# norm_pre in the rows of the first weight slot, six small constants in three transfers, the first x pieces ahead of the K slots

**Trace summary.** One profiled execution on the slowest core, in us unless ns is written; L12 is line 12 of the kernel. 1 busy time (PEld: TensorE's weight loads), 2 busy tenths in 40 slices (PEclk: granted clock), 3 DMA queues, 4 the chain that ended last, 5 costly groups with the idle time before them and its releaser, 6 DMA issues.

```text
span 361.8 us, 5419 instructions; the slowest of 8 cores (355.7 to 361.8 us)
## 1 busy us (share of the span) xinstructions
PE 336.7 (93%) x2028; PEld 296.3 (82%) x2028; DVE 245.6 (68%) x449; ACT 211.1 (58%) x395; POOL 0.2 (0%) x4
## 2 busy tenths in 40 slices
...
GB/s 172 305 302 318 215 157 203 226 244 235 92 152 262 77 2 0 183 95 147 188 89 0 24 180 95 183 132 60 93 111 29 265 107 210 303 241 301 296 182 59
DMA packets 29578, 59.13 MB, mean 163 GB/s; under 512 B 3904, under 2 KB 4544, under 8 KB 29552
## 3 DMA queue, kind: packets, MB, share of 16 engines
...
## 4 chain that ended last, share of the span: by engine, by line
PE 58%; DMA 8%; DVE 6%; ACT 2%; issue 1%; SPq 0%; ACTq 0%
PE pj L621 15%; PE pj L622 15%; PE pj L623 15%; DMA w_raw<-w 6%; PE tp L632 4%; PE pv L815 3%; DMA x_own<-x_tok 2%; PE sc L791 2%; PE sc L790 2%; DVE w_l L1068 1%; ACT e_sb L941 1%; ACT w_h L822 1%; PE sc L621 1%; DVE e_sb L1157 1%; PE pj L632 0%
## 5 line engine op out<-in xcount | busy, mean ns | idle before, releaser
L1068 DVE TENSOR_TENSOR w_l<-w_raw,w_h 128x512 fp32r<-128x512 f32 (+1 forms) x152 | 99.7, 687 | 40.2 <-ACT w_h L822 39.4
L822 ACT ACTIVATE w_h<-w_raw 128x512 fp32r<-128x512 f32 (+1 forms) x152 | 89.4, 625 | 47.9 <-DMA w_raw<-w 47.1
L621 PE MATMUL pj<-w_h,x_hl 128*128 128x256 f32 (+2 forms) x264 | 81.2, 308 | 5.5 <-DVE x_hl L1077 4.1
L623 PE MATMUL pj<-w_h,x_hl 128*128 128x256 f32 (+2 forms) x264 | 79.1, 300 | 0.0
L622 PE MATMUL pj<-w_l,x_hl 128*128 128x256 f32 (+2 forms) x264 | 79.1, 299 | 0.0
L621 PEld LDWEIGHTS pj<-w_h,x_hl 128*128 128x128 f32 x264 | 51.1, 194 | 8.0 <-DVE w_l L1068 5.4
L622 PEld LDWEIGHTS pj<-w_l,x_hl 128*128 128x128 f32 x264 | 51.1, 194 | 1.3 <-issue 0.2
L623 PEld LDWEIGHTS pj<-w_h,x_hl 128*128 128x128 f32 x264 | 51.0, 193 | 1.3
L621 PE MATMUL pj<-x_hl,w_h 128*128 128x512 f32 x120 | 47.9, 399 | 0.0
L622 PE MATMUL pj<-x_hl,w_h 128*128 128x512 f32 x120 | 46.8, 390 | 0.0
L623 PE MATMUL pj<-x_hl,w_l 128*128 128x512 f32 x120 | 46.8, 390 | 0.0
...
## 6 DMA issues: line engine op xcount, KB each, us to landing
w_raw<-w SPq DMA_DIRECT2D x148, 256.0 KB, 4.6
...
x_raw<-xq SPq DMA_DIRECT2D x4, 512.0 KB, 10.8
...
```

The lines of the kernel that those rows point to most:

```text
L621: pe.matmul(dst, a_h, b_h, start=start, stop=False)
L623: return pe.matmul(dst, a_l, b_h, start=False, stop=stop)
L822: return act.activation(dst, src, ACT.Copy, scale=scale)
L1068: dve.tensor_tensor(slot_at(w_l, m), slot_at(w_raw, m), f32(slot_at(w_h, m)), ALU.subtract).then_inc(w_lo, 1)
```

**Starting point.**

- median of 3 runs: 364.13 us (363.98 to 366.12)
- profiled execution: 363.6 us, span of its slowest core 361.8 us (cores 355.7 to 361.8)
- TensorE busy: 336.7 us, 93% of the span
- VectorE, ScalarE busy: 245.6 us (68%), 211.1 us (58%)
- TensorE, first 10 us of the span: 5.25 us busy
- TensorE, 10 to 20, 20 to 30, 30 to 40 us: 9.51, 10.00, 10.00 us busy
- mean busy share of the DMA engines, the same three stretches: 0.99, 0.91, 1.02
- issue to landing: `gpre`, `ident`, `tri_f`, `valid_sb`: 2.8, 11.4, 10.8, 3.4 us

**Task.**

```python
def rms_norm(x, g):
    y = x * lax.rsqrt(jnp.mean(x * x, axis=-1, keepdims=True) + EPS)
    return y * g

# x (1, 1024, 1024), w_in (1024, 6160): q, k, v, z_attn, f_logit, u_pool, z_pool
hn = rms_norm(h, norm_pre)
q, k, v, z_attn, f_logit, u_pool, z_pool = jnp.split(hn @ w_in, SPLIT_POINTS, axis=-1)
log_f = jax.nn.log_sigmoid(f_logit + b_f)
attn = forgetting_attention(q, k, v, log_f)        # 16 heads of 64, causal, softmax
attn = attn * jax.nn.silu(z_attn)
pool = multi_scale_pool(u_pool, w_pool, pool_scale) * jax.nn.silu(z_pool)
mix = jnp.concatenate([attn, pool], axis=-1) @ w_out
h = h + rms_norm(mix, norm_post)
h = h + jax.nn.sigmoid(h @ w_pg) * (p @ w_pe)
```

**Patch.** norm_pre travels in the first 8 columns of the transfer of slot 0. `tri` takes `b_f` along, and `ident` takes `pool_scale`; these two stay where the six were. `ramp` and `halo` become one transfer, which is issued at `masks`, after the second spread. In the script slot 0 comes first, then x pieces 0 and 1, and then slots 10 and 2. The wait for the two bf16 constants is now written at the first scores.

```diff
 ORDER = """
-xload0.0 gload l0 s0 l10 l2 xsplit0.0 xsplit0.1 xload0.1 l3 s3 l1 s1 xsplit0.2 xsplit0.3 xsplit0.4 xload0.2 s2
+l0 xload0.0 s0 xsplit0.0 xload0.1 l10 l2 xsplit0.1 l3 s3 l1 s1 xsplit0.2 xsplit0.3 xsplit0.4 xload0.2 s2 xload0.3
...
-    w0 = dram("w0", [V0_SLOTS, P, 2 * WIDE])
+    w0_g = dram("w0_g", [P, KB + 2 * WIDE])
+    w0 = dram("w0", [V0_SLOTS - 1, P, 2 * WIDE])
...
-    g_pre = dram("g_pre", [P, KB])
-    p_scale = dram("p_scale", [P, KB])
-    b_f = dram("b_f", [1, HEADS])
+    ident_scale = dram("ident_scale", [P, P + KB])
+    tri_b_f = dram("tri_b_f", [P, P + HEADS])
...
-    ramp = dram("ramp", [P, GROUPS, PAD])
-    halo = dram("halo", [P, PAD])
-    ident_in = dram("ident_in", [P, P])
-    tri_in = dram("tri_in", [P, P])
+    ramp_halo = dram("ramp_halo", [P, (GROUPS + 1) * PAD])
...
-        w0_raw, w0_l, o = pair_at("w0", [P, V0_SLOTS, 2 * WIDE], o)
+        w0_in_raw, w0_in_low, o = pair_at("w0", [P, KB + V0_SLOTS * 2 * WIDE], o)
+        gpre, first_in = w0_in_raw[:, 0:KB], w0_in_raw[:, 0:KB + 2 * WIDE]
+        w0_raw, w0_l = [t[:, KB:KB + V0_SLOTS * 2 * WIDE].rearrange("p (n c) -> p n c", n=V0_SLOTS) for t in (w0_in_raw, w0_in_low)]
...
-        SMALLS = 6
+        SMALLS = 2
...
                     n = SLOT_KEYS[m][2]
-                    sp.dma_start(w0_raw[:, n], w0[n]).then_inc(w0_in[n], 16)
+                    if n == 0:
+                        sp.dma_start(first_in, w0_g).then_inc(w0_in[n], 16)
+                    else:
+                        sp.dma_start(w0_raw[:, n], w0[n - 1]).then_inc(w0_in[n], 16)
                     return
...
-                elif e[0] == "gload":
-                    sp.dma_start(gpre[:], g_pre).then_inc(g_in, 16)
                 elif e[0] == "smalls":
-                    sp.dma_start(bf_sb[:], b_f.broadcast_to([P, HEADS])).then_inc(small_in, 16)
-                    sp.dma_start(ramp_sb[:], ramp).then_inc(small_in, 16)
-                    sp.dma_start(halo_sb[:], halo).then_inc(small_in, 16)
-                    sp.dma_start(pscale[:], p_scale).then_inc(small_in, 16)
-                    sp.dma_start(ident[:], ident_in).then_inc(small_in, 16)
-                    sp.dma_start(tri_f[:], tri_in).then_inc(small_in, 16)
+                    sp.dma_start(tri_bf[:], tri_b_f).then_inc(small_in, 16)
+                    sp.dma_start(ident_pscale[:], ident_scale).then_inc(small_in, 16)
                 elif e[0] == "masks":
                     sp.wait_ge(spread_done, XPARTS)
+                    sp.dma_start(ramp_halo_sb[:], ramp_halo).then_inc(ramp_in, 16)
                     sp.dma_start(valid_sb[:], valid.broadcast_to([HEADS, S])).then_inc(f_in, 16)
...
                     if n == 0:
+                        pe.wait_ge(consts, 3)
                         for b in SCORE_BANKS:
...
                     if j == 0 and k == 0:
-                        act.wait_ge(g_in, 16)
+                        act.wait_ge(w0_in[0], 16)
...
                 elif e[0] == "halo":
 
-                    dve.wait_ge(small_in, 16 * SMALLS)
+                    dve.wait_ge(ramp_in, 16)
                     dve.wait_ge(rinvb_done, XPARTS)
```

More of the change, by code:

```diff
@@ L116 @@
-g0.0:1 g0.0:2 g0.0:3 g0.0:4 g0.0:5 g0.0:6 g0.0:7 g0.0! g1.0:0 pe0.0! g1.0:1 g1.0:2 g1.0:3 g1.0:4 g1.0:5 g1.0:6
-g1.0:7 g1.0! g2.0:0 g2.0:1 g2.0:2 g2.0:3 g2.0:4 g2.0:5 g2.0:6 g2.0:7 pe1.0! g2.0!
+l0 xload0.0 s0 xsplit0.0 xload0.1 l10 l2 xsplit0.1 l3 s3 l1 s1 xsplit0.2 xsplit0.3 xsplit0.4 xload0.2 s2 xload0.3
+xsplit0.5 xload0.4 xload0.5 xsplit0.6 xsplit0.7 l4 s4 xload0.6 xload0.7 xload1.0 square0 l5 s5 v0.0:0 v0.1:0 v0.2:0
+v0.3:0 tload0 tload1 s10 tload2 tload3 smalls k0.0:0 square1 l7 k0.0:1 k0.0:2 square2 xsplit1.0 xsplit1.1 square3
@@ new lines @@
+rinv0 s7 v0.0:1 v0.1:1 v0.2:1 v0.3:1 v0.0:2 v0.1:2 xload1.1 l8 v0.2:2 v0.3:2 v0.0:3 v0.0! v0.1:3 v0.1! k0.0:3
+xload1.2 xload1.3 v0.2:3 l6 xsplit1.2 xsplit1.3 xsplit1.4 xsplit1.5 v0.3:3 v0.4:0 v0.5:0 v0.2! spread0 xsplit1.6
+v0.6:0 v0.7:0 v0.4:1 consts tload4 tload5 tload6 tload7 v0.5:1 v0.6:1 v0.7:1 xsplit1.7 v0.4:2 v0.5:2 v0.6:2 v0.7:2
+v0.4:3 square4 k0.0! s6 square5 square6 square7 s8 rinv1 k0.1:0 k0.1:1 v0.3! l9 s9 q0.0:0 v0.4! v0.5:3 v0.5! v0.6:3
+v0.6! v0.7:3 v0.7! l12 s12 halo l11 q0.0:1 spread1 l13 l14 k0.1:2 s13 s11 f_act k0.1:3 k0.1! s14 masks l15 s15 f_log
@@ new lines @@
+q0.0:2 q0.0:3 q0.0:4 q0.0:5 q0.0:6 l19 s19 l18 s18 l17 s17 l16 s16 l20 s20 q0.0:7 l21 u0.0:0 u0.0:1 u0.0:2 f_sum
+u0.0:3 s21 f_turn q0.0! u0.0! l22 u0.1:0 u0.1:1 u0.1:2 u0.1:3 u1.0:0 l24 s22 u0.1! u1.0:1 l25 u1.0:2 s24 l23 u1.0:3
+l27 unorm0 s23 s25 s27 slide0.0 l26 s26 u1.1:0 u1.1:1 pool0 u1.1:2 u1.1:3 q1.0:0 q1.0:1 q1.0:2 q1.0:3 cstore l29
+qt0.0:0 s29 l28 plsplit0 s28 l31 l30 s31 u1.0! s30 u1.1! l32 unorm1 s32 q1.0:4 q1.0:5 q1.0:6 q1.0:7 slide1.0 q1.0!
+l34 s34 slide1.1 l33 s33 u2.0:0 u2.0:1 qt1.0:0 u2.0:2 pool1 u2.0:3 l35 s35 plsplit1 l37 s37 u2.0! u2.1:0 l42 u2.1:1
@@ new lines @@
+u2.1:2 u2.1:3 u2.1! l36 s36 l38 unorm2 l39 s38 lin0.0:0 slide2.0 slide2.1 slide2.2 s39 l44 pool2 u3.0:0 u3.0:1
+u3.0:2 l41 s42 s41 plsplit2 l40 s40 lin0.0:1 lin0.0! u3.0:3 u3.1:0 u3.0! u3.1:1 u3.1:2 u3.1:3 u3.1! unorm3 slide3.0
+slide3.1 slide3.2 slide3.3 s44 pool3 qt0.0! l43 plsplit3 l46 s43 qt1.0! l49 s46 l45 s45 lin1.0:0 k1.0:0 s49 k1.0:1
+k1.0:2 k1.0:3 k1.1:0 lin1.0:1 k1.1:1 lin1.0! scores0 z0.0:0 shift0 l48 cload0 s48 l47 s47 l51 k1.1:2 exp0 k1.1:3
+z0.0:1 z0.0:2 k1.0! s51 l50 s50 cload1 turn0 turned0 l52 s52 scores1 shift1 l54 s54 l53 s53 z0.0:3 z0.0:4 z0.0:5
@@ new lines @@
+exp1 values0 z0.0:6 z0.0:7 k1.1! collect0 l55 s55 v1.0:0 v1.0:1 v1.0:2 v1.0:3 v1.0:4 l56 turn1 turned1 l61 scores2
+shift2 s56 l57 s57 v1.0:5 v1.0:6 v1.0:7 values1 z0.0! v1.0! collect1 v1.1:0 v1.1:1 v1.1:2 s61 l58 exp2 cload2 v1.1:3
+turn2 cload3 v1.1:4 scores3 shift3 exp3 s58 v1.1:5 v1.1:6 v1.1:7 v1.2:0 v1.2:1 v1.2:2 k2.0:0 k2.0:1 v1.2:3 k2.0:2
+k2.0:3 turned2 values2 collect2 k2.0! v1.1! turn3 v1.2:4 v1.2:5 v1.2:6 v1.2:7 v1.3:0 v1.3:1 l63 v1.2! s63 v1.3:2
+v1.3:3 v1.3:4 l59 v1.3:5 turned3 v1.3:6 zs0 v1.3:7 l62 s62 l64 k2.1:0 k2.1:1 cload4 k2.1:2 l60 s59 k2.1:3 k3.0:0
@@ new lines @@
+v1.3! l67 k2.1! k3.0:1 cload5 s60 s64 z1.0:0 scores4 zt0.0:0 shift4 exp4 values3 collect3 z1.0:1 k3.0:2 z1.0:2 turn4
+zt0.0! turned4 l66 k3.0:3 l68 k3.1:0 k3.0! s67 k3.1:1 s66 k3.1:2 l65 s65 k3.1:3 k3.1! z1.0:3 s68 l71 scores5 values4
+shift5 exp5 l69 collect4 z1.0:4 s69 z1.0:5 v2.0:0 v2.0:1 z1.0:6 z1.0:7 s71 l70 turn5 s70 scores6 l72 s72 z1.0!
+v2.0:2 v2.0:3 v2.0:4 v2.0:5 turned5 values5 v2.0:6 l73 cload6 shift6 exp6 v2.0:7 v2.1:0 turn6 turned6 l78 cload7
+v2.1:1 v2.1:2 v2.1:3 scores7 v2.1:4 v2.0! s73 k4.0:0 k4.0:1 k4.0:2 k4.0:3 v2.1:5 v2.1:6 v2.1:7 l75 s75 values6
@@ new lines @@
+v2.2:0 v2.2:1 v2.2:2 v2.2:3 v2.2:4 shift7 exp7 collect5 collect6 k4.0! v2.2:5 v2.2:6 v2.2:7 v2.3:0 v2.3:1 l74 v2.3:2
+v2.3:3 l77 v2.1! s74 v2.2! v2.3:4 v2.3:5 v2.3:6 v2.3:7 k4.1:0 turn7 turned7 cload8 s77 k4.1:1 k4.1:2 l76 s78 k4.1:3
+k4.1! k5.0:0 k5.0:1 l79 k5.0:2 s76 scores8 shift8 exp8 k5.0:3 zp0.0:0 k5.0! values7 l81 s81 l80 s79 zs1 k5.1:0
+k5.1:1 k5.1:2 l83 zp0.0:1 zp0.0:2 zp0.0:3 zp0.0:4 turn8 s80 v2.3! cload9 l82 collect7 k5.1:3 l84 s82 turned8 s83 l86
+values8 k5.1! l85 zp0.0:5 scores9 s84 zp0.0:6 shift9 l89 s89 v3.0:0 v3.0:1 v3.0:2 v3.0:3 l87 s86 l94 scores10 s85
@@ new lines @@
+exp9 turn9 s87 turned9 collect8 v3.0:4 v3.0:5 v3.0:6 v3.0:7 values9 shift10 v3.1:0 zp0.0:7 zp0.0! scores11 shift11
+v3.1:1 cload10 v3.1:2 v3.1:3 v3.1:4 v3.1:5 v3.1:6 v3.1:7 exp10 exp11 turn10 l88 s88 v3.2:0 v3.2:1 v3.2:2 v3.0! v3.1!
+v3.2:3 v3.2:4 v3.2:5 v3.2:6 v3.2:7 collect9 cload11 cload12 l91 v3.3:0 v3.3:1 v3.3:2 v3.3:3 v3.3:4 v3.3:5 v3.3:6
+v3.3:7 l90 s91 s94 l93 turn11 turned10 v3.2! values10 collect10 turned11 v3.3! l95 zs2 s95 pt0.0:0 pt0.0! s90 k6.0:0
+k6.0:1 k6.0:2 values11 l92 k6.0:3 k6.1:0 k6.0! k6.1:1 s92 k6.1:2 k6.1:3 zt1.0:0 collect11 s93 k6.1! zp1.0:0 zp1.0:1
@@ new lines @@
+zp1.0:2 zp1.0:3 l98 l96 s98 s96 zt2.0:0 zt1.0! l97 s97 zt2.0! l99 zp1.0:4 zp1.0:5 scores12 shift12 zp1.0:6 zp1.0:7
+l102 s102 k7.0:0 k7.0:1 zp1.0! l101 l105 s99 s105 exp12 gated0.4 l100 s100 scores13 shift13 turn12 gated4.6 k7.0:2
+k7.0:3 k7.0! k7.1:0 turned12 l106 pt1.0:0 pt1.0! cload13 cload14 l104 s104 k7.1:1 l103 k7.1:2 k7.1:3 s101 exp13
+values12 l108 k7.1! l107 l109 l119 s103 s108 s107 turn13 turned13 collect12 l110 s106 s110 l112 op0.0:0 l111 s109
+s111 l114 scores14 shift14 l116 s119 op0.0:1 s112 op0.0:2 op0.0:3 op0.0:4 op0.0:5 op0.0:6 op0.0:7 p_split op0.0!
@@ new lines @@
+op1.0:0 s114 late0 l113 l123 exp14 l118 s118 s123 l117 oa0.0 s113 s116 l115 s117 values13 s115 l124 l121 s121 l120
+l128 l125 turn14 turned14 op1.0:1 op1.0:2 op1.0:3 cload15 s120 collect13 s125 oa0.1 l122 scores15 oa1.0 oa1.1 l132
+oa2.0 oa2.1 shift15 l129 late1 l130 s128 s122 s132 exp15 op1.0:4 op1.0:5 op1.0:6 zs3 values14 s124 collect14 turn15
+turned15 pe0.0:0 s130 l126 s126 l127 s127 zt3.0:0 zt3.0! s129 l131 s131 l133 oa3.0 oa3.1 l135 s133 s135 l145
```

(55 more changed lines are left out.)

3 lines of the change are left out of this document (1 added, 2 removed).

**Effect.** Run time went down by 0.68%.

The changed kernel takes 362.23 us (median of 11 runs, 360.74 to 363.26), the kernel before 364.23 us beside it (median of 11, 363.36 to 366.67). The ratio is 0.9932, with a 95% interval of 0.9909 to 0.9955, so the gain is 0.7%, 1.6 to 3.3 us; the two medians differ by 2.0 us, a ratio of 0.9945, which lies inside that interval. In some executions the cores of one die, or of both, show a lower granted clock and the time is some per cent longer; such executions are left out of the times and ratios in this document, and as nearly all executions of the first batch of experiments were of that kind, only the first 20 us of its traces is read. The profiled execution has a span of 361.3 us on its slowest core, which is core 2 here and was core 1 before.

What follows compares the result with a forecast made beforehand. TensorE, 93% busy, was taken to set the pace. Start 1.7 plus clock 0.7, minus 0.4 for the late constant and 0.3 for later waits, gave about 1.7 us: 362.4 us, 8 times in 10 between 360.0 and 364.3.

Steps and rivals of the forecast that it cites:

- The earlier start: Start of TensorE's work: slot 0 issued first and x piece 1 third gain 1.2 to 2.2 us; 1.7 in the sum.
- a first matmul near 7.5: First matmul, before at 8.82 us: 0.9 us for the order plus 0.3 to 0.6 for the removed transfer.
- the small norm_pre transfer: First loads: removing this transfer of 128 rows of 32 bytes, ahead of slot 0, gains 0.3 to 0.6 us.
- The wait in front of the second group of matmuls: TensorE at 10.49 us, waiting for x piece 1: the 1.05 us of waiting should mostly go.
- The clock: TensorE, 10 to 20 us, granted clock 0.68: some may return, up to 2 us; 0.7 in the sum.
- The constant that is loaded late: VectorE at halo, after the second spread: stops 1.2 us, of which only about 0.4 us reaches TensorE.
- The merged constants: DMA, 10 to 40 us: some 1 us of small packets goes, but TensorE is busy: slack, no gain.
- 0.7 of losses: After the start: 0.4 us from the late ramp and halo, plus 0.3 us let go for later waits.
- later waits: Waits on slots that TensorE frees: they move along with the earlier start, with 0.3 us lost.
- The strongest way to the other side: Weight splits, 50 to 60 us: VectorE's stop and its in-order queue cost some 3 us more than the start gives, 366.0 us.

**Why the prediction was right, and which of its terms were off.**

**The main cause.** The change gains 2.0 us (364.23 to 362.23, ratio 0.9932, interval 0.9909 to 0.9955) because the first x pieces and the first weight slot are no longer queued behind transfers that are needed later. As a mark of how far TensorE has come, take the start of its second round of v groups, the work behind its first 24 matmuls of 272 columns and 18 of 512. On the mean of the eight cores it reaches that at 17.53 us in place of 20.06. Before, the 21 matmuls that need x piece 1 (the second piece) and those behind it began at 11.0 us and lasted to 15.8, almost 3 us after the split of the first K slot that comes next; now they begin at 8.1 and TensorE goes on at 12.7, right behind that split (12.5). With the new order alone it reached it at 18.1 us; with norm_pre folded into slot 0 and the old order, at 19.8 us. With both of these and the old constants the kernel took 0.9951 of the time before (0.9921 to 0.9980). With the merged constants alone it took 1.0038 (1.0001 to 1.0075). So the start gives the gain. How it splits between the order and norm_pre is read from the first 20 us of traces alone: the single times of these two kernels (365.54 us for the order, against one of 364.23 before; 370.01 for norm_pre in slot 0, against 367.24) allow no verdict and show no gain. Within the order, moving slot 0 up and moving x piece 1 up were not tried apart. With norm_pre folded in alone slot 0 was rounded 1.7 us earlier on the mean (4.96 against 6.70 us), while the group of matmuls that needs x piece 1 hardly moved (10.7 against 11.0 us); this says that x piece 1 is what binds.

The Trainium skill, page DMA: Bandwidth & Descriptors, section "Queues, rings and completion order", says that each DMA engine takes the descriptors of a ring in their order. The traces agree: on the mean of the cores x piece 1 was rounded at 6.5 us when it was issued third, at 7.6 when fourth, at 9.1 when fifth, behind two K slots, and at 9.4 when sixth.

**The earlier start was forecast at 1.2 to 2.2 us, and was 2.5 us.** The step that missed is the size of what slot 0 gains: a first matmul near 7.5 was forecast, and it came at 6.4 on the slowest core and at 6.5 on the mean. To take away the small norm_pre transfer was put at 0.3 to 0.6 us, for which no row was given. With only it gone the first matmul came at 7.2 us on the mean, 1.7 us earlier than the 8.93 of the kernel before, and 1.6 us earlier than the 8.8 of a kernel with the old start that ran in the same batch.

**The wait in front of the second group of matmuls was to go mostly, and did not.** It was 1.05 us and is 1.13 us on the slowest cores, where the first matmul and the group behind x piece 1 both moved by 2.4 us; on the mean of the eight cores it fell from 1.25 to 0.89 us. (The prediction also counted piece 1 as the seventh issue; it was the sixth.)

**The clock was to give 0.7 us, and gave nothing that can be seen.** The granted clock between 10 and 20 us did rise from 0.68 to 1.00 between the slowest cores. But TensorE then waited 1.95 us for the split of the first K slot, which ends near 13 us whatever the clock. In the changed kernel cores that ran the 21 matmuls behind x piece 1 in 2.6 us and cores that took 3.9 to 4.7 us reached the second round within 0.8 us of each other, 16.6 to 17.4. One core lost by it: after a wait of 3.2 us for that split it ran 13 of the next 18 matmuls at half the clock and arrived at 20.4. With nine more warm-up matmuls in the kernel before, four cores kept the full clock over 10 to 20 us, but the time was 1.0030 (0.9987 to 1.0073). So a large clock gain in the profile was worth nothing in time.

The Trainium skill, page TensorE: Matmul & The Clock Gate, section "What's actually happening", gives two rates for the array, 1.2 and 2.4 GHz. The traces agree: matmuls of 512 columns started every 0.43 us at the low level and every 0.23 us at the high one.

**The constant that is loaded late was to cost 0.4 us, and cost 0.1 us.** This is halo, a small step on VectorE in front of the way out of the second K half; its constant is now issued only after the second spread. The reading was right in kind: VectorE waits for the late transfer on four of eight cores, up to 2.0 us, against none on that transfer before. But what stands behind it is the rounding of K on ScalarE; TensorE's next stop, for a weight split on VectorE, ends 2.8 us after that rounding begins, on every core of both kernels. The rounding followed the copy of the second spread by 4.99 us on seven cores and 5.03 on one before, and by 4.99 on six, 5.03 and 5.62 us on two after. ScalarE's own work, two table loads of 1.28 us among it, covers nearly all of the wait.

**The merged constants were called slack and no gain of their own.** This held: alone they gained nothing (1.0038). What was not forecast is that they may help the early start to last. With the early start and six small transfers TensorE waited 0.3 to 0.8 us for `diag`, the tile from which the second spread (the matmuls that copy the second half of the row norms to all partitions) is made, on five of eight cores, and needed 29.8 us from the second round to the second spread; with the merged constants no core waited there, and it was 29.0 us. In kernels with the late start it was 28.4 to 28.7 us, with six small transfers or with two. The two ratios, 0.9951 and 0.9932, come from two batches of runs and have intervals that overlap, so how much of the gain rests on this stays open.

**The sum.** 1.7 us was forecast, made of 1.7 for the start, 0.7 for the clock and 0.7 of losses. Measured is 2.0 us: about 2.5 us at 20 us of the span, 2.1 us at the second spread, 2.1 us at the first scores and 1.5 us at the ninth head (means of the cores of one execution each). The 0.3 us that was let go for later waits was thus 0.4 us up to the first scores and 1.0 us up to the ninth head, halo included. The mean spans of these two executions differ by only 0.7 us, 358.9 and 358.2. So do their times, 363.6 and 362.93 us: the one before was faster than its median, the one after slower. The 2.0 us is that of the medians of 11 timed runs. The total was close because two errors, a start that was too small and a clock that gave nothing, stood on opposite sides; that is luck. The strongest way to the other side, a stop of VectorE that costs more than the start gives, did not come about; the stop was there and fell beside ScalarE's table loads. (Its 366.0 us does not follow from its "some 3 us" either: with 1.7 us gained at the start that is 365.4.)
